# Paired heads on the two halves of TensorE, the recurrent state as 64x64 blocks, and rounded rows stacked with their rests

## What was changed

The scores of the recurrence are made for both heads of a pair in one group of products, head 0 into bank 2 and head 1 into bank 3, with the two halves of the array's rows in turn; four groups take the place of eight, and VectorE masks both heads of a chunk after each. The attention values of two heads are made together, every second turn, with the two heads in turn on the two halves of the array's columns. The state S2 is kept as one 64x64 block for each head instead of a 128x128 block-diagonal tile, so that its products are 64x64 and alternate as well, and its update is one VectorE operation instead of four. The rounded rows and their rests stand in one tile, at partitions 0 and 32 (mLSTM) or 0 and 64 (attention), zero elsewhere, and the selection matrices have their ones in both places: one product adds both.

```diff
@@ -149,8 +149,8 @@
         resets = at("resets", [P, D], BF16, M0 + 6400)
-        sel4 = at("sel4", [MH, MH, P], F32R, M0 + 8448)
-        sel8 = at("sel8", [FH, FH, P], F32R, M0 + 10496)
+        sel4 = at("sel4", [32 + MH, MH, P], F32R, M0 + 8448)
+        sel8 = at("sel8", [64 + FH, FH, P], F32R, M0 + 10496)
         eye = at("eye", [P, CH_T], F32, M0 + 14592)
@@ -165,7 +165,7 @@
         GR = at("GR", [MH, 4, S], F32, A0 + 49216)
-        GRS = at("GRS", [MH, 4, S], F32R, A0 + 49216)
+        GRS = at("GRS", [32 + MH, 2, S], F32R, A0 + 49216)
         GA = at("GA", [MH, 8, S], F32, A0 + 53312)
@@ -196,7 +196,7 @@
         fr = at("fr", [FH, 3, S], F32, C0 + 4160)
-        frs = at("frs", [FH, 2, 384], F32R, M0 + 6400)
+        frs = at("frs", [64 + FH, 384], F32R, M0 + 6400)
         lora = at("lora", [P, 2, 512], F32, A0 + 24576)
@@ -238,7 +238,7 @@
         ZS = at("ZS", [P, NPAIR, RN], F32, A0 + 45056)
-        S2 = at("S2", [P, NPAIR, P], F32, A0 + 47104)
+        S2 = at("S2", [P, NPAIR, RN], F32, A0 + 47104)
         YT = at("YT", [P, 4, S], F32, A0 + 90112)
@@ -381,7 +381,8 @@
             link(nc.gpsimd.memset(plain(sel4[:, :, :]), 1.0))
-            keep(sel4[:, :, :], [[-1, MH], [0, P]], 0, 1, ALU.is_equal)
+            keep(sel4[0:32, :, :], [[-1, MH], [0, P]], 0, 1, ALU.is_equal)
+            keep(sel4[32:32 + MH, :, :], [[-1, MH], [0, P]], 0, 1, ALU.is_equal)
             link(nc.gpsimd.memset(mask_m[:, :, :, :], 1.0))
@@ -401,7 +402,8 @@
             link(nc.gpsimd.memset(plain(sel8[:, :, :]), 1.0))
-            keep(sel8[:, :, :], [[-1, FH], [0, P]], 0, 1, ALU.is_equal)
+            keep(sel8[0:64, :, :], [[-1, FH], [0, P]], 0, 1, ALU.is_equal)
+            keep(sel8[64:64 + FH, :, :], [[-1, FH], [0, P]], 0, 1, ALU.is_equal)
@@ -748,7 +750,7 @@
                 if h >= 2:
-                    act.wait_ge(sem("fo_mm"), h - 1)
+                    act.wait_ge(sem("fo_mm"), h // 2)
                 nc.scalar.copy(fpt[:, h % 2, :], PS[:, 4, 0:384]).then_inc(sem("fpt_ready"), 1)
@@ -768,7 +770,7 @@
-                act.wait_ge(sem("fo_mm"), 4 * half + 4)
+                act.wait_ge(sem("fo_mm"), 2 * half + 2)
                 nc.scalar.copy(YFH[:, 2 * half:2 * half + 2, :].rearrange("p c s -> p (c s)"), PS[:, 5, :]).then_inc(
@@ -855,7 +857,7 @@
-                act.wait_ge(sem("sc_mm"), 2 * NCH + l + 1)
+                act.wait_ge(sem("sc_mm"), NCH + l + 1)
                 nc.scalar.copy(SC[:, :, l, :], list_parts(l)[:, :, 1, :]).then_inc(sem("list_rest"), 1)
@@ -1148,10 +1150,7 @@
                 wait("w_ready", 2 * h - 2)
-                for part_ in range(2):
-                    last = mm(PS[:, 6 + h % 2, :], sel4[:, h, :], GRS[:, 2 * part_:2 * part_ + 2, :], start=part_ == 0,
-                              stop=part_ == 1)
-                last.then_inc(sem("mb_mm"), 1)
+                mm(PS[:, 6 + h % 2, :], sel4[:, h, :], GRS[:, :, :], start=True, stop=True).then_inc(sem("mb_mm"), 1)
@@ -1275,7 +1274,7 @@
                     for h2 in range(2):
-                        last = mm(PS[64 * h2:64 * h2 + 64, 7, c * S:(c + 1) * S], plain(sel8[:, 2 * q + h2, 0:64]), rn8[:, :],
+                        last = mm(PS[64 * h2:64 * h2 + 64, 7, c * S:(c + 1) * S], plain(sel8[0:FH, 2 * q + h2, 0:64]), rn8[:, :],
                                   start=True, stop=True)
@@ -1299,13 +1298,14 @@
-            def r_scores(n):
-
-                wait("pk_ready", n)
-                b = 64 * (n % 2)
+            def r_scores(c):
+
+                wait("pk_ready", c)
                 for q in range(NPAIR):
-                    last = mm(PS[:, 3, q * P:(q + 1) * P], BK[b:b + 64, q, n // 2, :, :].rearrange("p a t -> p (a t)"),
-                              CR[b:b + 64, q, n // 2, :, :].rearrange("p a t -> p (a t)"), start=True, stop=True)
+                    for h2 in range(2):
+                        rows = slice(64 * h2, 64 * h2 + 64)
+                        last = mm(PS[:, 2 + h2, q * P:(q + 1) * P], BK[rows, q, c, :, :].rearrange("p a t -> p (a t)"),
+                                  CR[rows, q, c, :, :].rearrange("p a t -> p (a t)"), start=True, stop=True)
                 last.then_inc(sem("sc_mm"), 1)
@@ -1322,14 +1322,14 @@
                     by_token(m - 1)
-                    r_scores(m - 1)
+                if m % 2:
+                    r_scores(m // 2)
...
             by_token(7)
-            r_scores(7)
             wait("tok_ready", 2 * NCH)
@@ -1359,10 +1359,8 @@
                        stop=False, skip_group_check=True)
-                for part_ in range(2):
-                    last = mm(PS[:, score_bank(h), 0:384], sel8[:, h, :], frs[:, part_, :], start=False,
-                              stop=part_ == 1, skip_group_check=True)
-                last.then_inc(sem("fs_mm"), 1)
+                mm(PS[:, score_bank(h), 0:384], sel8[:, h, :], frs[:, :], start=False, stop=True,
+                   skip_group_check=True).then_inc(sem("fs_mm"), 1)
@@ -1371,17 +1369,18 @@
-            def f_values(h):
-                wait("fpt_ready", h + 1)
-                if h == 4:
+            def f_values(c):
+                wait("fpt_ready", 2 * c + 2)
+                if c == 2:
                     wait("yfl_ready", 1)
-                b = 64 * (h % 2)
                 for t in range(NT):
...
                         k = 0 if t == 0 else 1 + sb
-                        last = mm(PS[b:b + 64, 5, (h // 2 % 2) * S + t * P:(h // 2 % 2) * S + (t + 1) * P],
-                                  fv[:, sb, h * FD:(h + 1) * FD], fpt[:, h % 2, k * P:(k + 1) * P], start=(sb == 0),
-                                  stop=(sb == t))
+                        for h2 in range(2):
+                            h = 2 * c + h2
+                            last = mm(PS[64 * h2:64 * h2 + 64, 5, (c % 2) * S + t * P:(c % 2) * S + (t + 1) * P],
+                                      fv[:, sb, h * FD:(h + 1) * FD], fpt[:, h2, k * P:(k + 1) * P], start=(sb == 0),
+                                      stop=(sb == t))
                 last.then_inc(sem("fo_mm"), 1)
@@ -1390,7 +1389,7 @@
                     wait("gg_ready", 1)
-                    wait("pk_ready", 2 * NCH)
+                    wait("pk_ready", NCH)
                 wait(f"inv_added{half}", evacuated(k - 1, True))
@@ -1424,7 +1423,7 @@
                         if c:
-                            mm(dst, CR[:, q, c, 0, :], S2[:, q, rows], start=True, stop=True)
+                            mm(dst, CR[rows, q, c, 0, :], S2[rows, q, :], start=True, stop=True)
                         last = mm(dst, PK[:, c, h2, q, 0:64], UV[:, c, q, rows], start=(c == 0), stop=True,
@@ -1445,12 +1444,17 @@
                     for q in range(NPAIR):
-                        last = mm(PS[:, 2, q * P:(q + 1) * P], BKT[:, c, q, :], UV[:, c, q, :], start=True, stop=True)
+                        for h2 in range(2):
+                            rows = slice(64 * h2, 64 * h2 + 64)
+                            last = mm(PS[rows, 2, q * 64:(q + 1) * 64], BKT[:, c, q, rows], UV[:, c, q, rows], start=True,
+                                      stop=True)
                     last.then_inc(sem("su_mm"), 1)
...
                     for q in range(NPAIR):
-                        mm(PS[:, 1, q * 64:(q + 1) * 64], S2[:, q, :], CR[:, q, c, 1, :], start=(q == 0), stop=True,
-                           skip_group_check=True)
+                        for h2 in range(2):
+                            rows = slice(64 * h2, 64 * h2 + 64)
+                            mm(PS[rows, 1, q * 64:(q + 1) * 64], S2[rows, q, :], CR[rows, q, c, 1, :], start=(q == 0),
+                               stop=True, skip_group_check=True)
                 for q in range(NPAIR):
@@ -1472,7 +1476,8 @@
                 gate_part(24 + h)
-                f_values(h)
+                if h % 2:
+                    f_values(h // 2)
@@ -1689,6 +1694,7 @@
+            V.memset(plain(GRS[:, :, :]), 0.0)
             link(V.memset(ST[:, 127:128], 1.0))
@@ -1733,8 +1739,8 @@
             V.tensor_tensor(GA[:, 0:2, :], GA[:, 2:4, :], GA[:, 6:8, :], ALU.add)
-            link(V.tensor_copy(GRS[:, 0:2, :], GA[:, 6:8, :]))
-            V.tensor_tensor(GRS[:, 2:4, :], GA[:, 6:8, :], plain(GRS[:, 0:2, :]), ALU.subtract).then_inc(
+            link(V.tensor_copy(GRS[0:MH, :, :], GA[:, 6:8, :]))
+            V.tensor_tensor(GRS[32:32 + MH, :, :], GA[:, 6:8, :], plain(GRS[0:MH, :, :]), ALU.subtract).then_inc(
                 sem("m_ready"), 1)
@@ -1988,19 +1994,22 @@
-            def masked_rwkv(n):
-
-                wait("sc_mm", n + 1)
-                if n == 6:
+            def masked_rwkv(c):
+
+                wait("sc_mm", c + 1)
+                if c == 3:
                     wait("bon_mm", 1)
-                rows = slice(64 * (n % 2), 64 * (n % 2) + 64)
-                units = slice(NPAIR * (n // 2), NPAIR * (n // 2) + NPAIR)
-                made = PS[:, 3, :].rearrange("p (q n) -> p q n", n=P)
```

(46 more changed lines are left out.)

## What the kernel has to compute

```python
def _forgetting_attention(q, k, v, f_logit):
    ...
    q, k, v = heads(q), heads(k), heads(v)          # (B, 8, S, 64)
    log_f = jax.nn.log_sigmoid(f_logit.astype(jnp.float32))
    c = jnp.cumsum(log_f, axis=1).transpose(0, 2, 1)
    scale = FOX_HEAD_DIM ** -0.5
    outs = []
    for blk in range(S // Q_BLOCK):
        q0 = blk * Q_BLOCK
        q1 = q0 + Q_BLOCK
        s = jnp.einsum('bhqd,bhkd->bhqk', q[:, :, q0:q1], k[:, :, :q1]).astype(jnp.float32) * scale
        s = s + c[:, :, q0:q1, None] - c[:, :, None, :q1]
        causal = jnp.arange(q0, q1)[:, None] >= jnp.arange(q1)[None, :]
        s = jnp.where(causal, s, -jnp.inf)
        p = jax.nn.softmax(s, axis=-1).astype(v.dtype)
        outs.append(jnp.einsum('bhqk,bhkd->bhqd', p, v[:, :, :q1]))
    ...

def _rwkv7_time_mix(r, k, v, w_lora, a_lora, g_lora, w0, w2, a0, a2, g2, k_k, k_a, r_k, ln_g, ln_b):
    ...
    def frame_step(state, inp):
        r_t, w_t, k_t, v_t, kk_t, a_t = inp
        sa = jnp.einsum('bhij,bhj->bhi', state, -kk_t)
        state = (state * w_t[:, :, None, :] + sa[..., None] * (kk_t * a_t)[:, :, None, :]
                 + v_t[..., None] * k_t[:, :, None, :])
        return state, jnp.einsum('bhij,bhj->bhi', state, r_t)
    ...

def second_block(x, w_in, ...):
    p = x @ w_in[l]
    ...
    y_fox = _forgetting_attention(q, k, v, f_logit + fox_f_bias[l])
    y_rwkv = _rwkv7_time_mix(r_r, r_k, r_v, r_wl, r_al, r_gl, ...)
    merged = (jax.nn.sigmoid(gate_fox) * (y_fox @ p_fox[l])
              + jax.nn.sigmoid(gate_rwkv) * (y_rwkv @ p_rwkv[l]))
    x = _layer_norm(DN_ALPHA * x + merged @ w_o[l], ln1_g[l], ln1_b[l])
    x = _layer_norm(DN_ALPHA * x + _peer(x, ...), ln2_g[l], ln2_b[l])
    return x
```

## Where the time went without the edit

| what | before |
|---|---|
| time, median of 3 (lowest to highest) | 1471.98 us (1470.68 to 1478.38) |
| profiled execution: own time, span | 1475.9 us, 1474.2 us |
| TensorE products, weight loads busy | 1415.0 us (96%), 1260.2 us (85%) |
| VectorE, ScalarE, GpSimd busy | 898.2, 858.4, 779.4 us |
| chain that ended last, by line | L1033 on TensorE 49%, L396 on GpSimd 19%, issue 14% |
| mean granted clock of TensorE | 0.983 |

### Its profile

The page is one execution under the profiler, slowest core; times in us unless marked ns, Lnnn a source line. Parts: engine busy times, 40 slices in busy tenths (PEclk is TensorE's granted clock), DMA queues, the critical chain, the costliest instruction groups (busy, mean ns, idle before and its releaser), DMA issues.

```text
span 1474.2 us, 29358 instructions
## 1 busy us (share of the span) xinstructions
PE 1415.0 (96%) x9818; PEld 1260.2 (85%) x9818; DVE 898.2 (61%) x1928; ACT 858.4 (58%) x1441; POOL 779.4 (53%) x348
## 2 busy tenths in 40 slices
PE   7999999998999999979999999999998999999997
PEld 6778998887887767869999999999997888788886
DVE  3574641214457553452999719999996766565555
ACT  5475654447544555454766758888884454444543
POOL 5866988876655422777899986676750000000000
PEclk9999999999899999989999999999999999999999
DMA  4633656655333311644545555665657777666552
GB/s 175 214 123 115 200 186 189 188 166 172 124 134 115 116 59 33 210 170 158 174 165 195 169 192 172 196 191 180 197 165 257 243 240 236 223 214 197 190 194 100
DMA packets 75354, 255.62 MB, mean 173 GB/s; under 512 B 8472, under 2 KB 8856, under 8 KB 75032
## 3 DMA queue, kind: packets, MB, share of 16 engines
q1 hardware_dynamic: 64192, 231.76, 48.8%
q10 hardware_dynamic: 11096, 22.95, 4.6%
HBM read 244.20 MB, written 10.49 MB: 173 GB/s over the span
## 4 chain that ended last, share of the span: by engine, by line
PE 56%; POOL 20%; issue 14%; DVE 6%; ACT 2%; DMA 1%; POOLq 0%; ACTq 0%; DVEq 0%; SPq 0%
PE PS L1033 49%; POOL WL L396 19%; PE PS L1581 2%; PE PS L1403 1%; PE PS L1307 1%; PE PS L1360 1%; DMA RAW<-weights 0%; PE PS L1382 0%; DVE GA L1732 0%; DMA fbias<-fox_bias 0%; POOL KK L436 0%; DVE GA L1731 0%; PE PS L1363 0%; DVE BK L1935 0%; ACT WH L454 0%
## 5 line engine op out<-in xcount | busy, mean ns | idle before, releaser
L396 POOL TENSOR_TENSOR WL<-RAW,WH 128x1024 fp32r<-128x1024 f32 x306 | 756.1, 2484 | 307.5 <-ACT WH L454 227.7
L1033 PE MATMUL PS<-XH,WH 128*128 128x256 f32 x1648 | 474.7, 288 | 11.3 <-DVE SH L1915 4.6
L1033 PE MATMUL PS<-XL,WH 128*128 128x256 f32 x1648 | 469.4, 285 | 0.0
L1033 PE MATMUL PS<-XH,WL 128*128 128x256 f32 x1648 | 469.4, 285 | 0.0
L929 ACT CAST WH<-RAW 128x1024 fp32r<-128x1024 f32 x252 | 265.0, 1052 | 248.8 <-PE PS L1033 229.7
L1033 PEld LDWEIGHTS PS<-XH,WH 128*128 128x128 f32 x1648 | 319.3, 194 | 19.2 <-issue 9.9
L1033 PEld LDWEIGHTS PS<-XL,WH 128*128 128x128 f32 x1648 | 319.5, 194 | 0.3 <-issue 0.2
L1033 PEld LDWEIGHTS PS<-XH,WL 128*128 128x128 f32 x1648 | 319.2, 194 | 0.0
L454 ACT CAST WH<-RAW 128x1024 fp32r<-128x1024 f32 x184 | 191.4, 1049 | 109.7 <-PE PS L1033 88.1
L2358 DVE TENSOR_TENSOR WL<-RAW,WH 128x1024 fp32r<-128x1024 f32 x128 | 156.5, 1223 | 93.2 <-ACT WH L929 92.9
L1033 PE MATMUL PS<-WH,CH 128*128 128x512 f32 x512 | 201.2, 393 | 7.4 <-DVE CL L2337 7.4
(11 more groups left out here) (404 smaller groups left out, 1921.3 us busy)
## 6 DMA issues: line engine op xcount, KB each, us to landing
RAW<-weights SPq DMA_DIRECT2D x438, 512.0 KB, 3.5
gates_rest<-stage ACTq DMA_DIRECT2D x32, 256.0 KB, 4.5
stage<-gates_rest ACTq DMA_DIRECT2D x32, 256.0 KB, 3.5
H<-x SPq DMA_DIRECT2D x2, 512.0 KB, 4.8
LG<-rows ACTq DMA_DIRECT2D x2, 512.0 KB, 5.4
LB<-rows ACTq DMA_DIRECT2D x2, 512.0 KB, 6.3
x<-H ACTq DMA_DIRECT2D x1, 1024.0 KB, 5.6
H<-x ACTq DMA_DIRECT2D x1, 1024.0 KB, 4.8
```

Source lines behind the costliest of these rows:

```text
L396: nc.gpsimd.tensor_tensor(WL[:, slot, :], RAW[:, slot, :], plain(WH[:, slot, :]), ALU.subtract).then_inc(w_lo, 1)
L1033: last = mm(dst, a, b, start=start and k == 0, stop=stop and k == len(pairs) - 1)
```

## Expected

TensorE was taken to set the pace through the state recurrence, so its savings should shorten the end almost one for one: 11.7 us less 1 and 1.2 us, net 9.5 us, giving 1462.5 us, range 1457 to 1468.

## On the chip

About level: a run takes 0.23% less time than it did.

The changed kernel takes 1471.15 us (median, 1465.01 to 1474.26) beside 1472.99 us of the kernel before on the same chips; the ratio is 0.9977, 95% interval 0.9966 to 0.9988. The ratio says 3.4 us faster, the medians differ by 1.8, and 9.5 us had been forecast; the time lies outside the stated range. The profiled execution, 1474.26 us at a mean granted clock of 0.979, is the slowest of twenty; the fastest took 1465.01 us at 0.986.

A forecast was written before the change was run, and what follows sets the result against it.

The forecast's parts named there:

- selections, zeroing and waits: Deductions: 1 us for an added early GpSimd selection and zeroing two row tiles, 1.2 us for waits uncovered by shorter TensorE phases.
- Halves that alternate do overlap: TensorE products alternating array halves: 0.043 us a call measured with 64 columns, about 0.07 estimated with 128.
- Scores: Recurrent scores on TensorE: eight groups, about 9 us, become four of sixteen calls at 1.1 us; 4.5 us saved.
- Values: Attention values on TensorE: 0.80 us for six calls, eight times; made in pairs, 3.2 us saved.
- Stacked rows with rests: One TensorE product replaces two that together hold 0.61 us, eight times: 0.25 us each, 2 us saved.
- The rival that 128-column weights would not overlap: Halves fail to overlap, pace passes to VectorE and GpSimd, selection and zeroing remain: about 1475 us; slower given 0.04.
- key-by-update and output products: State products on TensorE, 1.00 and 0.93 us, become sixteen alternating calls of about 0.63, three times each: 2 us saved.
- The mLSTM gate product: TensorE product that also halves, in a stretch where GpSimd's splits end the chain: no saving.
- a help to the inversion: Fewer VectorE mask and state operations and earlier last scores help the inversion begin; no size given.
- the losses that were named: Early GpSimd selection of 1.08 us and zeroing, 1 us taken off; uncovered waits, 1.2 us taken off.
- The selection on GpSimd: One more selection of 1.08 us early on GpSimd, where splits are on the chain; with zeroing, 1 us taken off.
- Uncovered waits: Waits that the shorter TensorE phases uncover: 1.2 us taken off the saving.

## Review

### Why the prediction was wrong

The prediction summed 11.7 us of TensorE time saved, took off 2.2 us for selections, zeroing and waits, and gave 1462.5 us. The time was 1471.15 us, by the ratio 0.23% (3.4 us) below the kernel before.

**The main cause: products of 64 and of 128 rows by turns.** The change made the state's product a 64x64 block, and left it in turns with the in-chunk product of 128 rows that adds to the same result. Between two changes of height two calls and four calls both take 0.26 us, of the 0.33 us that the profile models for them from first start to last end, so a group starts only when the one before is nearly through; sixteen calls of one height take 0.61 us, 0.04 us each. A chunk step has 32 such calls; they took 4.10 us, where the kernel before started four of them every 0.12 us. With the same products, only ordered so that the 64-row ones come first, they took 1.23 us; three steps give 8.6 us. The clock made it worse: in the profiled execution the granted clock behind the first and the third step was 0.61 and 0.58 (mostly the lower of the two levels, 1.2 GHz), and the work from there to the transposes of the next turn took 8.70 and 8.07 us, where it takes 5.73 and 5.18 at full clock, 5.9 us more. That the thin stretch draws the clock down is inferred from how often the two come together: behind five of the six steps of 4.1 us, behind none of the twelve steps of 2.1 us or less. Together that is the 14.4 us by which this stage is longer than with the products grouped, and with that one reordering the kernel took 1456.97 us (kernel before: 1474.64). With the state alone put back to a 128x128 tile it took 1456.91 us; the state's change alone, on the kernel before, cost 14.4 us (1489.06 against 1474.64).

"Mode switching requires drain", says the Trainium skill, "TensorEngine Tiling (Array Packing)", Tiling Modes, Key Properties: a change of tiling mode, not just of tile, empties the engine. The traces agree: a group between two such changes took 0.26 us, whether of two calls or of four.

**The step of the prediction that failed** is the list of what the change touches on TensorE. It priced the product of keys and updates that makes the new state and the state's product for the output, both grouped by height in the code, and passed over the third, the one by which the state enters a chunk; leaving it out puts its cost at unchanged. The number of its calls did stay. But the 32 calls in which it takes part went to 4.10 us, where the same order in 128-row calls took 1.09. The diff shows it: inside one loop body one call went from all partitions to `rows`, the next did not.

**Halves that alternate do overlap: right, and near to the size.** Scores: eight groups of 1.09 us became four of 1.09 us, 4.4 us saved (4.5 said). Values: 0.80 us for six calls became 0.81 for twelve, four groups in place of eight, 3.2 us (3.2 said; slightly less in the three turns where a step of 128-row calls slides in beside them, 1.73 us for both before and 1.79 with the state put back). Stacked rows with rests: one product of 0.29 to 0.37 us, to the next start, for two of 0.54, 1.7 us over eight heads (2 said). The rival that 128-column weights would not overlap is refuted by 0.068 us a call.

**The state's blocks are worth next to nothing.** 2 us had been put down for the key-by-update and output products. They do fall, from 0.89 and 0.93 us with the state put back to 0.62 and 0.61, 1.8 us in three turns. But even with the products grouped the step itself is dearer than with 128-row calls throughout (from the start of the values, 2.04 us against 1.79), because the latter slide in beside the values, of the same shape, and the 64-row ones did not. Over the stage that leaves 0.4 us (44.85 against 45.25 us), and no difference in the time (1456.97 and 1456.91).

**The rest of the change is worth more than was said.** With the state put back and the rest kept it saves 17.7 us (1474.64 to 1456.91), where the same terms had been put at 9.7. The products that were priced account for 9.3 (4.4, 3.2 and 1.7). The mLSTM gate product, which had been put at nothing because GpSimd's splits end the chain there, gave 0.9: from the transposes of the gate rows (L1137 before, L1139 after) to those that follow the four heads (L1011, L1013) TensorE took 40.87 us before and 39.95 after. In the kernel before, TensorE also waited 2.6 us for VectorE at the start of the inversion; after, there is no wait in that stretch. The waits of TensorE between 455 and 500 us, before:

```profile
PE PS L1403 <- DVE inv_T L2090: 2.6, 2, 2.4
```

VectorE comes to the inversion from the row chain of the forget gate. The end of that chain, on VectorE before and after:

```profile
467.42 2.51 DVE L2044 CAST frs<-fr 8x256 fp32r<-8x256 f32 x1
469.97 2.36 DVE L2045 TENSOR_TENSOR frs<-fr,frs 8x128 fp32r<-8x128 f32 x1
472.26 2.61 DVE L2046 TENSOR_TENSOR frs<-fr,frs 8x256 fp32r<-8x256 f32 x1
```

```profile
459.53 0.28 DVE L2055 CAST frs<-fr 8x256 fp32r<-8x256 f32 x1
459.84 2.38 DVE L2056 TENSOR_TENSOR frs<-fr,frs 8x128 fp32r<-8x128 f32 x1
462.15 0.41 DVE L2057 TENSOR_TENSOR frs<-fr,frs 8x256 fp32r<-8x256 f32 x1
```

Two of the operations are over 2 us shorter after; the whole chain takes 12.4 us (450.19 to 462.56) instead of 16.8 (458.07 to 474.87). The long ones last about as long as a weight split of GpSimd (2.40 us), which runs at that time; and each of them ends within 0.3 us after the end of a split, while the two short ones start just as a split ends; that the long ones wait for GpSimd is an inference, not tested. The prediction named a help to the inversion and gave it no price. Some 5 us are left. They may be the clock's: from 350 to 451 us it was granted 0.93 in the kernel before, again 0.93 where only the state was changed, but 0.98 in the changed kernel and 0.97 and 0.98 with the reordering and with the state put back; 0.05 of 101 us is 5 us. The gain is there in every profile: from the first LoRA product to the inversion TensorE took 95.65 us in the kernel before and 95.67 with only the state changed, but 88.84 to 88.93 in all four kernels with the new scores, 6.8 us less, of which the scores are 4.4. Why the clock is higher there was not tested.

**Of the losses that were named, only the waits show.** The selection on GpSimd cost 1.5 us more there (2.58 against 1.08), the mLSTM's 0.7 us (1.32 against 0.62). TensorE did reach the transposes of the mLSTM's gate rows 2.2 us late (69.14 against 66.90). But the kernel with only the state changed, which has the old selections, reached them at 69.41, and the changed kernel with a step's products grouped within each pair of heads, which has the new selections, at 66.69. What goes with the delay is the granted clock of the first 67 us: 0.95 to 0.97 in the late profiles, 1.00 in the two early ones. The zeroing of the attention's row tile took 0.38 us just ahead of a wait of VectorE of 2.61 us for TensorE, and so cost nothing. Uncovered waits did appear, and of the size said (1.2 us): TensorE's idle time from the first LoRA product to the inversion rose from 3.4 to 4.5 us, and over the chunk steps from 1.4 to 1.7; the 2.6 us that went away at the inversion outweigh them.

### What to carry to other kernels

Before making some products shorter in rows, list the products that come in turns with them: count the switches of height in program order, take 0.26 us for each group between two switches as the floor (measured here with fp32 products of 64 columns, 64x64 and 128x64 by turns, at a granted clock of 1.00), and order the calls so that one height comes after the other. A tile cut to its non-zero blocks changes the shape of some of the calls around it and not of others: here it cost 14.4 us with the calls by turns and brought nothing measurable with them grouped. A busy share near 100% does not rule this out; compare the distances between starts for the same calls, and look at the granted clock right behind a thin stretch.

### What the runs showed of the hardware

- A group of two and a group of four 64-column calls, bounded by calls of the other height, take the same 0.26 us; a single switch between two groups of sixteen is hardly visible (0.61 and 0.62 us for the groups, 1.23 for both). Halves that alternate within one height start calls 0.04 us apart.
- 128-row calls of 64 columns slid in among the attention values of the same shape (the step began 0.70 us after the start of the values, where 64-row calls began 0.81 us after it).
- Behind 4.10 us of switching the granted clock fell in five of six steps (three in the changed kernel, three with the state alone changed), to between 0.58 and 0.64 over the 8 to 11 us that follow; behind steps of 2.10 and 1.23 us it fell in none of six, nor behind the six steps of 128-row calls. Behind one step of 4.10 us it stayed at 1.00. What sets that apart stays open.
